# The position bias of two attentions, added to the logits in PSUM by VectorE through a reversed view, in place of a matmul with a reversal matrix

### What is the reference?

```python
s = jnp.einsum('bhqd,bhjd->bhqj', q, k) * scale
s = s + bias_h[:, rel_bucket(qpos[:, None] - kpos[None, :])]   # one value per head and distance
s = jnp.where(qpos >= kpos, s, -jnp.inf)
p = jax.nn.softmax(s, axis=-1)
o = jnp.einsum('bhqj,bhjd->bhqd', p, v)
```

### What was edited?

The table of constants by distance is laid out in ascending distance, so that partition p of `F` holds, at position w-1-j, the bias of the distance between query p and key j. VectorE adds `F`, read with a step of minus one, to the logits in PSUM in place, ahead of the row maximum. TensorE no longer multiplies with `rev`, and the first matmul of queries and keys opens the bank. The wait for the table's DMA moves from TensorE to VectorE. The reversal matrix leaves the constants.

```diff
-C_ID, C_UP, C_ONE, C_SU, C_JROW, C_REV, C_IDX, C_IDX8 = 0, 128, 256, 384, 512, 640, 768, 776
-C_W = 784
+C_ID, C_UP, C_ONE, C_SU, C_JROW, C_IDX, C_IDX8 = 0, 128, 256, 384, 512, 640, 648
+C_W = 656
...
-    for col in range(2 * SEQ - 1):
-        d = SEQ - 1 - col
+    for col in range(P + SEQ - 1):
+        d = col - (P - 1)
...
# VectorE
                 def maxima(g):
                     t, hs = gs[g]
+                    w = 512 // len(hs)
+                    s = ps[:, s_banks[g % len(s_banks)], :].rearrange("p (h s) -> p h s", h=len(hs))
+                    if g == 0:
+                        dve.wait_ge(F_in, 16 if heads == EH else 32)
                     dve.wait_ge(s_ps, first + g + 1)
                     if g >= 2:
                         dve.wait_ge(p_sb, exps[g - 2])
-                    mine(dve.tensor_reduce(rmx[:, g % 2, 0:len(hs)], ps[:, s_banks[g % len(s_banks)], :].rearrange("p (h s) -> p h s", h=len(hs)), AX_X, ALU.max))
+                    mine(dve.tensor_tensor(s, s, F[:, hs[0]:hs[0] + len(hs), w - 1::-1], ALU.add))
+                    settle()
+                    mine(dve.tensor_reduce(rmx[:, g % 2, 0:len(hs)], s, AX_X, ALU.max))
                     settle()
...
# TensorE
                     o = ps[:, s_banks[g % len(s_banks)], :]
-                    mm(o.rearrange("p (h s) -> p h s", h=len(hs)), rev, F[:, hs[0]:hs[0] + len(hs), SEQ - w:SEQ], start=True)
                     for m, h in enumerate(hs):
-                        ins = mm(o[:, m * w:(m + 1) * w], q[:, h, t * P:t * P + P], k[:, h // 2, 0:w])
+                        ins = mm(o[:, m * w:(m + 1) * w], q[:, h, t * P:t * P + P], k[:, h // 2, 0:w], start=(m == 0))
                     ins.then_inc(s_ps, 1)
...
-                    pe.wait_ge(F_in, 16)
...
-                    pe.wait_ge(F_in, 32)
```

More of the change, by code:

```diff
@@ L57, in shape_constants @@
     c[:, C_JROW:C_JROW + P] = i[None, :]
-    c[:, C_REV:C_REV + P] = i[:, None] + i[None, :] == P - 1
     c[:, C_IDX:C_IDX + NE] = np.arange(NE)
@@ L181, in trunk @@
         jrow = con[:, C_JROW:C_JROW + P]
-        rev = con[:, C_REV:C_REV + P]
         PADW = SEQ + CONV - 1
@@ L801, in attention @@
                 gs = groups(heads)
+                F = F_e if heads == EH else F_o
                 def maxima(g):
                     t, hs = gs[g]
+                    w = 512 // len(hs)
+                    s = ps[:, s_banks[g % len(s_banks)], :].rearrange("p (h s) -> p h s", h=len(hs))
+                    if g == 0:
+                        dve.wait_ge(F_in, 16 if heads == EH else 32)
                     dve.wait_ge(s_ps, first + g + 1)
@@ L1361, in attention @@
             def attention(heads, first, work, s_banks, t_banks, banks):
-                F = F_e if heads == EH else F_o
                 q = qz_e if heads == EH else qz_o
```

### What did one profiled run look like?

One profiled execution on the slowest core, in us unless ns is written; L12 is line 12 of the kernel. 1 busy time (PEld: TensorE's weight loads), 2 busy tenths in 40 slices (PEclk: granted clock), 3 DMA queues, 4 the chain that ended last, 5 costly groups with the idle time before them and its releaser, 6 DMA issues.

```text
span 1622.5 us, 22598 instructions
## 1 busy us (share of the span) xinstructions
PE 1559.0 (96%) x8312; PEld 1310.2 (81%) x8312; DVE 1215.4 (75%) x1029; ACT 995.7 (61%) x839; POOL 22.6 (1%) x30
## 2 busy tenths in 40 slices
PE   6999999999899889999999999999999999999996
PEld 6898789999787768888888887887887888887884
DVE  3579764544733578888888889888888888888886
ACT  3565533434355357777776777777767777776773
POOL 2000100000000000000000000000000000000000
PEclk9999999999899989999999999999999999999998
DMA  9533355564533249999999999998998998998991
GB/s 324 162 130 117 127 198 195 174 214 156 182 130 104 78 141 349 371 330 343 364 343 344 361 344 322 375 356 316 368 366 308 366 367 310 359 370 298 369 377 40
DMA packets 196384, 440.07 MB, mean 271 GB/s; under 512 B 7007, under 2 KB 29599, under 8 KB 196352
## 3 DMA queue, kind: packets, MB, share of 16 engines
q1 hardware_dynamic: 193904, 431.39, 74.4%
q0 software_dynamic: 2448, 8.23, 1.7%
HBM read 438.48 MB, written 1.11 MB: 271 GB/s over the span
## 4 chain that ended last, share of the span: by engine, by line
PE 88%; DVE 8%; issue 2%; ACT 2%; DMA 1%; DVEq 0%; SPq 0%; ACTq 0%
PE ps L1296 85%; DVE w_lo L774 2%; PE ps L1735 1%; DMA raw<-in_even_w_in_dram 1%; DVE stat L843 1%; DVE xn L851 1%; PE ps L1390 0%; DVE xn L858 0%; DVE aT_lo L1090 0%; DVE xn L868 0%; ACT w_hi L492 0%; DVE t_lo L780 0%; ACT arena L525 0%; PE ps L1322 0%; ACT t_hi L499 0%
## 5 line engine op out<-in xcount | busy, mean ns | idle before, releaser
L774 DVE TENSOR_TENSOR w_lo<-raw,w_hi 128x2048 fp32r<-128x2048 f32 x408 | 928.3, 2290 | 196.4 <-ACT w_hi L492 196.4
L492 ACT ACTIVATE w_hi<-raw 128x2048 fp32r<-128x2048 f32 x408 | 780.9, 1917 | 218.3 <-PE ps L1296 215.8
L1296 PE MATMUL ps<-w_hi,t_hi 128*128 128x512 f32 x1096 | 442.4, 404 | 8.3 <-DVE t_lo L780 2.8
L1296 PE MATMUL ps<-w_hi,t_lo 128*128 128x512 f32 x1096 | 428.4, 391 | 0.0
L1296 PE MATMUL ps<-w_lo,t_hi 128*128 128x512 f32 x1096 | 428.1, 391 | 0.0
L1296 PEld LDWEIGHTS ps<-w_hi,t_hi 128*128 128x128 f32 x1096 | 207.4, 189 | 49.3 <-issue 5.1
L1296 PEld LDWEIGHTS ps<-w_hi,t_lo 128*128 128x128 f32 x1096 | 206.4, 188 | 44.5
L1296 PEld LDWEIGHTS ps<-w_lo,t_hi 128*128 128x128 f32 x1096 | 207.0, 189 | 38.4
L1296 PE MATMUL ps<-t_hi,w_hi 128*128 128x256 f32 x672 | 195.2, 291 | 7.0 <-DVE w_lo L978 3.1
L1296 PE MATMUL ps<-w_hi,aT_hi 128*128 128x512 f32 x496 | 198.9, 401 | 0.0
L1296 PE MATMUL ps<-w_hi,aT_lo 128*128 128x512 f32 x496 | 193.4, 390 | 0.0
(11 more groups left out here) (210 smaller groups left out, 1015.8 us busy)
## 6 DMA issues: line engine op xcount, KB each, us to landing
raw<-in_moe_w_in_dram SPq DMA_DIRECT2D x224, 1024.0 KB, 7.3
raw<-in_moe_w_down_dram SPq DMA_DIRECT2D x112, 1024.0 KB, 7.1
raw<-in_ffn_w_in_dram SPq DMA_DIRECT2D x22, 1024.0 KB, 5.2
raw<-in_even_w_in_dram SPq DMA_DIRECT2D x17, 1024.0 KB, 10.5
raw<-in_odd_w_qkv_dram SPq DMA_DIRECT2D x12, 1024.0 KB, 5.1
raw<-in_ffn_w_down_dram SPq DMA_DIRECT2D x11, 1024.0 KB, 5.6
raw<-in_even_w_out_dram SPq DMA_DIRECT2D x6, 1024.0 KB, 4.8
raw<-in_odd_w_out_dram SPq DMA_DIRECT2D x4, 1024.0 KB, 4.9
```

What stands on the lines that cost most here:

```text
L492: act.activation(w_hi[:, n % CUT, :], raw[:, n % RAW, :], ACT.Copy).then_inc(hi_done, 1)
L774: dve.tensor_tensor(w_lo[:, n % CUT, :], raw[:, n % RAW, :], w_hi[:, n % CUT, :].bitcast(F32), ALU.subtract).then_inc(lo_done, 1)
L1296: return pe.matmul(o, a, b, start=start, stop=True, skip_group_check=True)
```

### How long did it take before?

| | before |
|---|---|
| time, median of 3 runs | 1623.66 us (1620.46 to 1624.28) |
| span of the profiled execution | 1622.5 us |
| PE (TensorE matmul) busy | 1559.0 us, 96% |
| DVE (VectorE) busy | 1215.4 us, 75% |
| ACT (ScalarE) busy | 995.7 us, 61% |
| chain that ended last | PE 88%, DVE 8%, issue 2%, ACT 2%, DMA 1% |
| 58 to 154 us (even attention and most of the mixer) | PE busy 94.11 of 96.00, DVE 71.49 |
| 465 to 548 us (odd attention) | PE busy 78.94 of 83.00, DVE 31.06 |
| 600 to 1620 us (experts) | PE busy 1002.82 of 1020.00, DMA share 0.93 |

### What did the forecast say?

The prediction took TensorE to bound both attentions and stay 98% busy in the experts; 15.3 us of removed matmuls less 1.4 us of exposed additions gave 13.9 us, so 1623.66 us became 1609.8 us, between 1606.0 and 1615.0 us.

### Faster or slower?

New time over old: 0.9911, so faster.

| | before | after |
|---|---|---|
| time, median | 1623.97 us (1620.46 to 1624.38, 4 runs) | 1608.88 us (1607.15 to 1609.39, 4 runs) |
| span of the profiled execution | 1622.5 us | 1605.3 us |
| PE busy | 1559.0 us | 1541.5 us |
| DVE busy | 1215.4 us | 1227.5 us |

The ratio is 0.9911, with a 95% interval of 0.9899 to 0.9923, that is 14.4 us of 1623.97 (12.5 to 16.4); the medians lie 15.1 us apart. The profiled execution of after is the fastest of its four, so the 17.2 us between the two spans are more than the change is worth.

A forecast was written before the change was run, and what follows sets the result against it.

The forecast's parts named there:

- TensorE bounds the attentions: Both attentions: TensorE busy 78.94 of 83.00 us in the odd one, 94.11 of 96.00 us in the even one's stretch.
- 0.85 us for each matmul, 15.3 us in all: TensorE in both attentions: 18 removed float32 reversal matmuls, each holding it 0.85 us, save 15.3 us.
- A reversed read costs as much as an ascending one, 0.72 us with the start of the next: VectorE's 18 added 128x512 additions from PSUM: descending read costs no more than ascending, about 0.72 us each, 13 us.
- The additions show in two places, 1.4 us: TensorE's waits at 524.05 us (first-half split) and 548.14 us (normalised second half) each grow about 0.72 us, 1.4 us together.
- A slack of 3.7 us in the short steps hides the additions: Late attention steps: tenth group's exponentials end at 536.46 us, transposes start at 540.20 us; 3.7 us hides nearly all additions.
- the worst case of the forecast: Descending read costs eight times ordinary, 5.5 us an addition: 21 us lost, 15.3 gained, about 1629 us; chance of slower 0.03.
- The experts take the gain over: Experts after the attentions: they pass on the gain, since their loads are released by weight units used up earlier.
- The sum: Whole kernel: 15.3 us for removed matmuls less 1.4 us of exposed additions gives 13.9 us gained, to 1609.8 us.

### Why was the prediction right, and where its terms were off?

**The main cause.** The kernel became faster because 18 full float32 matmuls left TensorE, the engine that bounds it. With these matmuls alone put back into the changed kernel it took 1625.4 us against 1608.9 us: they are worth 16.5 us.

**TensorE bounds the attentions: right.** In the even attention, where VectorE is the second busiest engine and takes all six additions, the five distances between the marks (VectorE's negated maximum of each group) shrank by 4.2 us, 0.84 us for each matmul, and no wait of TensorE appeared.

**0.85 us for each matmul, 15.3 us in all: right.** The distance between the starts was the right reading. The records' own busy time, 19.0 us, would have been too much, since neighbours overlap in it. The marks give 0.84 us in the even attention and, with the additions left out, 0.86 us in the odd one. The put-back measured 16.5 us, which is 15.3 us within the noise of the medians. The two records of one such matmul start 0.43 us apart and it holds TensorE for 0.85 us, against 0.23 us for one fp32r matmul of 512 columns in this trace, 3.7 times as long. The Trainium skill, FP8 and Floating Point Precision, section "TensorE Precision Notes", has true float32 in four passes through the array; the trace agrees roughly.

**A reversed read costs as much as an ascending one, 0.72 us with the start of the next: right.** It took 0.70 us, and the maximum follows at 0.73 us.

**The additions show in two places, 1.4 us: this step fell short.** The two places were TensorE's waits for the split of the first half of the odd attention's output and for the normalised second half. They grew by 0.74 and 0.6 us, as forecast. A third was overlooked, 0.74 us ahead of the third group's logits in the odd attention, where ScalarE takes the projection's keys out of PSUM behind the exponentials; before the change this chain ended before TensorE asked, and it does so too with the additions in and the matmuls put back. It holds two additions, and one more per group raised the wait to 2.2 us. The three waits make 2.1 us in place of 1.4 us.

**What the additions cost in time.** With them left out the kernel took 1605.75 us, 3.1 us less than with them, and doing them twice cost another 3.5 us, in which 3.0 us of further waits stand. The microsecond between 2.1 and 3.1 us is within the noise of four runs each. There is a candidate for it, not a proof: in three of four profiles of kernels that do the addition with this order of work, the granted clock fell to half right behind the longest wait (1.93 us or more), and in the trace measured for it this lengthened the step by 1.5 us. With ScalarE's rounding moved ahead of the exponentials, so that the wait fell to 0.45 us, the clock stayed full and the kernel took 1607.5 us, 1.3 us less, where up to 3.1 us had been expected; the same move without the additions gave 1606.4 us.

**A slack of 3.7 us in the short steps hides the additions: hidden they were, but the slack was read at the wrong place.** The 3.7 us run from the end of a group's exponentials to the transposes of its probabilities on TensorE. With one bank for logits TensorE needs the end of the exponentials before that, to open the bank for the next group: 2.0 us after it before the change, and 1.3 us after it now, less by the addition. The slack up to the transposes is 2.2 us now, since the step itself also became 0.85 us shorter, which the forecast left out. With two additions TensorE waited 0.5 us with the next logits for the exponentials, at one step. So work added to this chain had 2.0 us of room in a step, not 3.7 us, and the worst case of the forecast, an addition of 5.5 us, would have overrun it by an estimated 3.5 us a step in place of 1.8 us.

**The experts take the gain over: right.** From the last maximum to the end it was 1081.4 us before and 1081.9 us after, and 1080.1 to 1081.8 us in the profiles of the six variants. The reason given, weight loads released earlier, was not tested by itself.

**The sum.** Forecast were 13.9 us, and the medians lie 15.1 us apart, the ratio 0.9911 (0.9899 to 0.9923) making it 14.4 us (12.5 to 16.4). What the traces name is 15.3 us for the matmuls less 2.1 us of waits, 13.2 us, inside that interval. By these terms the forecast gain was 0.7 us too large, while the measured one lies 0.5 to 1.2 us above it: that the forecast came so near is in part luck. The one or two microseconds that no term names are as large as what differs between executions without any change of the work: from 59.0 to 60.3 us at the first mark, and from 347.9 to 350.1 us between the two attentions, the longer time with the lower granted clock (0.93 in place of 0.97 over 200 to 250 us). With the table of constants padded to its old width the kernel took 0.9 us more, which is within that noise.

### What carries over to other kernels?

A matmul that only rearranges or adds a table is paid at full price on an engine that bounds the kernel, and a float32 one cost nearly four fp32r ones here; a second operand read with a negative step gives the reversal to VectorE for the price of a plain addition. Price a removed matmul by the distance between the starts around it, not by the busy time of its records. For work moved to an engine with slack, follow every queue that it delays, and not only its own chain: the three waits that grew here were for work that stands behind the exponentials in ScalarE's order, or in VectorE's order behind a weight split that they delayed. Count the slack to the first reader or overwriter of the result, here the next logits in the only bank, and in the step as it will be, shortened by what was removed. And where one profile of each kernel is compared, compare marks within a stretch: the eleven distances of the odd attention gave 0.86 us for a matmul, 0.01 us from the reading of the starts, while a stretch that the change hardly touched differed by 2 us.

### What did the runs show of the hardware?

The reversed read of a 128x512 float32 operand beside one in PSUM took 697 ns against 689 ns for an ascending one. A stop of TensorE of 1.93 us was followed by half clock in two profiles of kernels with the addition and one of 2.7 us in a third, and in the profile of the changed kernel a stop of 1.93 us was not; behind stops of 1.2 and 0.45 us at the same place the clock stayed full. Between the two attentions, where the waits were the same, the mean granted clock over 200 to 250 us was 0.97 in four profiles of the changed kernel and its variants without the matmuls and 0.93 in two, and the stretch took 347.9 to 348.5 us or 350.1 us.
